# Scores of two groups in a row in the prompt's attention, and background matmuls spread between single key tiles

### What is the reference?

```python
def _block_attention(q, k, v):
    ...
    def one_block(q_blk):
        s = jnp.einsum("bqkgd,bskd->bkgqs", q_blk, k, preferred_element_type=jnp.float32) * scale
        p = jax.nn.softmax(s, axis=-1).astype(v.dtype)
        return jnp.einsum("bkgqs,bskd->bqkgd", p, v)
    ...
def _mixer_layer(x, ln_w, w_in, q_norm, k_norm, w_f, b_f, w_out):
    h = _rmsnorm(x, ln_w)
    proj = jnp.einsum("bsd,de->bse", h, w_in)
    q, k, v, g_a, u_f, g_f = jnp.split(proj, SPLITS, axis=-1)
    q = _apply_rope(_rmsnorm(q.reshape(B, S, N_Q_HEADS, HEAD_DIM), q_norm), cos, sin)
    k = _apply_rope(_rmsnorm(k.reshape(B, S, N_KV_HEADS, HEAD_DIM), k_norm), cos, sin)
    y_attn = _block_attention(q, k, v) * jax.nn.silu(g_a)
    y_four = _fourier_mix(u_f, w_f, b_f) * jax.nn.silu(g_f)
    y = jnp.concatenate([y_attn, y_four], axis=-1)
    return x + jnp.einsum("bse,ed->bsd", y, w_out)
```

### What does the change do?

The entry A is split into S (scores of a group), E (its exponential), V (the values of one unit), F and G (the end of a pair of heads). During the prompt's attention groups go in cycles of two: the scores of groups i + 2 and i + 3 are made in a row, then the values of groups i and i + 1. Background entries get their places by unit and not by group, and stand behind each unit's values. In the sample's attention scores and values alternate as before, and the background entries of two groups stand behind units of the second. The numbers in AFTER are distances, now in units. The end of a pair of heads is one reciprocal and two wide products, of which the first releases the accumulator and the second is made one unit later. The transform's inputs y1b and mtb have one buffer where they had two. One more group is made before the background starts. The mapping of scores to banks is the same for groups of two.

```diff
 AFTER = {
-    "tg": lambda x: [(x[1:], 4)],
-    "eg": lambda x: [(("tg",) + x[1:], 2)],
...
+    "tg": lambda x: [(x[1:], 9)],
+    "eg": lambda x: [(("tg",) + x[1:], 5)],
...
+class Attention:
...
+    def upto(self, s, e):
+        while self.s <= min(s, NG - 1) or self.e <= min(e, NG - 1):
+            if self.s <= min(s, NG - 1):
+                self.plan.append(("S", self.s))
+                self.s += 1
+            else:
+                self.plan.append(("E", self.e))
+                self.e += 1
+
+    def unit(self, u):
+        C, hp, kt = u
+        self.plan.append(("V", UNIT_NO[u]))
+        if self.late:
+            self.plan.append(self.late.pop())
+        if kt == nkt(C) - 1:
+            self.plan.append(("F", C, hp))
+            self.late = [("G", C, hp)]
...
+    def cycle(self, i, burst, at):
+        pair_ = [g for g in (i, i + 1) if g < NG]
+        held = []
...
+        for g in pair_:
+            if not burst:
+                self.upto(g + 2, g + 1)
+            elif g == i:
+                self.upto(i + 3, i + 1)
+                self.upto(i + 3, i + 2)
+            else:
+                self.upto(i + 3, i + 3)
+            for u in GROUPS[g]:
...
+                self.unit(u)
+                held += at.pop(UNIT_NO[u], [])
+                if burst or g > i or g == NG - 1:
+                    self.plan += held
+                    held = []
...
-        c, span = 0.0, hi - lo - 6
...
+        c, span = 0.0, hi - lo - 12
...
-            now = lo + 3 + int(c / tot * span)
+            now = lo + 6 + int(c / tot * span)
...
-    for i in range(NG):
-        if i >= N_EARLY:
-            plan.append(("A", i))
-        for at in bg:
-            plan += at.get(i, [])
+    for i in range(N_EARLY, NG, 2):
+        att.cycle(i, GROUPS[i][0][0] < NC_P, at)
...
-    mtb = [get((2, 512), BF16) for _ in range(2)]
-    y1b = [get((2, 512), BF16) for _ in range(2)]
+    mtb = get((2, 512), BF16)
+    y1b = get((2, 512), BF16)
...
-        def finalize(C, hp):
+        def gated(C, hp):
...
             e.reciprocal(rcp, a4[:, :, 64]).then_inc(S["rc"], 1)
-            e.wait_ge(S["rc"], H + 1)
...
-            for t in range(2):
-                for ab in range(2):
-                    c0 = ab * 256 + hp * 64
-                    ins = e.scalar_tensor_tensor(yb2[:, t, c0:c0 + 64], acc(H, t, ab)[:, 0:64], rcp[:, t * 2 + ab:t * 2 + ab + 1],
-                                                 sga[C % 2][:, t, c0:c0 + 64], ALU.mult, ALU.mult)
-            ins.then_inc(S["y"], 1)
+            e.tensor_tensor(acs.rearrange("p (t ab) d -> p t ab d", t=2),
+                            bank(ACC + H % N_ACC)[:, 0:260].rearrange("p (t ab d) -> p t ab d", t=2, d=65)[:, :, :, 0:64],
+                            sga[C % 2].rearrange("p t (ab c) -> p t ab c", ab=2)[:, :, :, hp * 64:(hp + 1) * 64],
+                            ALU.mult).then_inc(S["ac"], 1)
+
+        def divided(C, hp):
...
+            e.tensor_tensor(yb2.rearrange("p t (ab c) -> p t ab c", ab=2)[:, :, :, hp * 64:(hp + 1) * 64],
+                            acs.rearrange("p (t ab) d -> p t ab d", t=2),
+                            rcp.rearrange("p (t ab) -> p t ab", t=2).unsqueeze(3).to_broadcast([128, 2, 2, 64]),
+                            ALU.mult).then_inc(S["y"], 1)
...
-                if C >= 2:
-                    e.wait_ge(S["fxm"], 4 * (C - 1))
+                if C:
+                    e.wait_ge(S["fxm"], 4 * C)
```

More of the change, by code:

```diff
@@ L110 @@
 ACC = sum(SIZES)
-BG = list(range(ACC + 2, 8))
+N_ACC = 2
+BG = list(range(ACC + N_ACC, 8))
 UNITS = [(C, hp, kt) for C in range(NCH) for hp in range(4) for kt in range(nkt(C))]
@@ L255, in merge @@
     return [x for _, _, _, x in both]
-EARLY = {32: [0, 1, 2, 3], 33: [4, 5, 6, 7, 8]}
-N_EARLY = 9
+EARLY = {32: [0, 1, 2, 3], 33: [4, 5, 6, 7, 8, 9]}
+N_EARLY = 10
 NEEDED_BY = {"h": "tr", "kn": "kt", "qn": "qt", "eg": "fo"}
@@ L319 @@
 AFTER = {
-    "tg": lambda x: [(x[1:], 4)],
-    "eg": lambda x: [(("tg",) + x[1:], 2)],
-    "qn": lambda x: [(("qq", x[1]), 3)],
-    "kn": lambda x: [(("kq", x[1]), 3)],
-    "of": lambda x: [(("os", x[1]), 2)],
+    "tg": lambda x: [(x[1:], 9)],
+    "eg": lambda x: [(("tg",) + x[1:], 5)],
+    "qn": lambda x: [(("qq", x[1]), 7)],
+    "kn": lambda x: [(("kq", x[1]), 7)],
+    "of": lambda x: [(("os", x[1]), 5)],
 }
@@ L335, with __init__, single @@
 }
+class Attention:
+    def __init__(self, plan):
+        self.plan, self.s, self.e, self.late = plan, 0, 0, []
+    def upto(self, s, e):
[14 more added lines that the diff above has]
+            self.late = [("G", C, hp)]
+    def single(self, i):
+        self.upto(i + 2, i + 1)
+        for u in GROUPS[i]:
+            self.unit(u)
+    def cycle(self, i, burst, at):
+        pair_ = [g for g in (i, i + 1) if g < NG]
+        held = []
+        starts = [u for g in pair_ for u in GROUPS[g] if u[2] == 0]
+        for g in pair_:
[7 more added lines that the diff above has]
+            for u in GROUPS[g]:
+                if N_ACC == 1 and starts and u == starts[-1]:
+                    rest = [n for gg in pair_ for v in GROUPS[gg] for n in [UNIT_NO[v]] if n >= UNIT_NO[u]]
+                    self.plan += held + [x for n in rest for x in at.pop(n, [])]
+                    held = []
+                self.unit(u)
+                held += at.pop(UNIT_NO[u], [])
+                if burst or g > i or g == NG - 1:
+                    self.plan += held
+                    held = []
+        assert not held
 def make_plan():
@@ L346, in make_plan @@
     side_first, side_its, side_last = pass1(NP, NT)
-    plan += last[:2] + side_first[:8] + [("A", i) for i in EARLY[NP]] + last[2:3] + side_first[8:]
-    plan += [("A", i) for i in EARLY[NP + 1]] + last[3:]
+    att = Attention(plan)
+    plan += last[:2] + side_first[:8]
+    for i in EARLY[NP]:
+        att.single(i)
+    plan += last[2:3] + side_first[8:]
+    for i in EARLY[NP + 1]:
+        att.single(i)
+    plan += last[3:]
     side = [x for it in side_its for x in it] + side_last
@@ L359, in make_plan @@
         c += cost(x)
-    bg = []
+    at = {}
     for C in range(NCH):
         m = inside_long(beside_long(merge(window(C), sides[C])) if C < NC_P else window(C))
-        lo, hi = GROUP_OF[C, 0, 0], GROUP_OF[C, 3, nkt(C) - 1]
+        lo, hi = UNIT_NO[C, 0, 0], UNIT_NO[C, 3, nkt(C) - 1]
         tot = float(sum(cost(x) for x in m))
         if C == 0:
-            lo = max(0, N_EARLY - 3)
-        c, span = 0.0, hi - lo - 6
-        at, done = {}, {}
+            lo = UNIT_NO[GROUPS[N_EARLY][0]] - 6
+        c, span = 0.0, hi - lo - 12
+        done = {}
         for x in m:
-            now = lo + 3 + int(c / tot * span)
+            now = lo + 6 + int(c / tot * span)
             if x[0] in AFTER:
@@ L375, in make_plan @@
             c += cost(x)
-        bg.append(at)
-    for i in range(NG):
-        if i >= N_EARLY:
-            plan.append(("A", i))
-        for at in bg:
-            plan += at.get(i, [])
-    plan += tail(NCH - 1)
+    for i in range(N_EARLY, NG, 2):
+        att.cycle(i, GROUPS[i][0][0] < NC_P, at)
+    assert not at
+    plan += att.late + tail(NCH - 1)
     return plan
@@ L428 @@
 NX, NX_EARLY = 4, 8
+NPT = 3
 PLAN, XSLOT, XBEFORE = place_loads(make_plan(), NX, NX_EARLY)
@@ L448 @@
 for _i, _x in enumerate(PLAN):
-    if _x[0] == "A" and len(_banks) == 8:
+    if _x[0] == "S" and len(_banks) == 8:
         PRE_USE = dict(LAST_USE)
@@ L534, in build @@
     st = contextlib.ExitStack()
-    ARENA_BYTES = 207 * 1024
+    ARENA_BYTES = 212736
     arena = st.enter_context(nc.sbuf_tensor("arena", [128, ARENA_BYTES // 4], F32))
@@ L556, in build @@
              "ksq kss kms krs kn kr ktm kT qm qx qsq qss qms qrs qn qr qtm qT gam gc th gs gfm fxm xT fom fo "
-             "gtm gt zm z qk ex pv rc y ytm yTa om ra bn osq oss oms ors yo").split()
+             "gtm gt zm z qk ex pv ac rc y ytm yTa om ra bn osq oss oms ors yo").split()
     S = {n: st.enter_context(nc.semaphore(n)) for n in names}
@@ L610, in build @@
     th = [get((512,), F32) for _ in range(2)]
-    pT = [get((512 * max(SIZES),), BF16) for _ in range(3)]
+    pT = [get((512 * SIZES[n % 2],), BF16) for n in range(NPT)]
+    acs = get((4, 64), F32)
     yb2 = get((2, 512), BF16)
@@ L627, in acc @@
     def acc(H, t, ab):
-        return bank(ACC + H % 2)[:, (t * 2 + ab) * 65:(t * 2 + ab + 1) * 65]
+        return bank(ACC + H % N_ACC)[:, (t * 2 + ab) * 65:(t * 2 + ab + 1) * 65]
     def piece(i, u, ab, sz):
-        return S_BASE[i % 2] + (ab * sz + u) // 2, (u % 2) * 256
+        return S_BASE[i % 2] + (ab * sz + u) // 2, (ab * sz + u) % 2 * 256
     def job(T):
@@ L675, in scores, with values @@
             ins.then_inc(S["qk"], 1)
-        def values(i):
+        def values(n):
+            C, hp, kt = UNITS[n]
+            H = 4 * C + hp
+            i = GROUP_OF[C, hp, kt]
             g = GROUPS[i]
[L680 to L694, removed]
-                for t in range(2):
```

(72 more changed lines are left out.)

### What does the profiler show before the change?

The page is one execution under the profiler, slowest core; times in us unless marked ns, Lnnn a source line. Parts: engine busy times, 40 slices in busy tenths (PEclk is TensorE's granted clock), DMA queues, the critical chain, the costliest instruction groups (busy, mean ns, idle before and its releaser), DMA issues.

```text
span 2405.8 us, 83106 instructions; the slowest of 8 cores (2397.0 to 2405.8 us)
## 1 busy us (share of the span) xinstructions
PE 2224.2 (92%) x30224; PEld 1192.7 (50%) x30224; DVE 1156.8 (48%) x2866; ACT 2108.9 (88%) x2337; POOL 649.1 (27%) x1065
## 2 busy tenths in 40 slices
PE   5988799999999999999999999999999999999997
PEld 3544445555455554555555545555555555555553
DVE  3774576666766667666675643132323232323213
ACT  3647688888888888888888999999999999999996
POOL 3781343233432344223442322020202020202000
PEclk9998899999999999999999999999999999999998
DMA  8944222222212222222212210101010101010100
GB/s 263 317 147 133 87 85 67 99 85 77 68 57 87 84 77 68 67 85 86 77 61 73 77 49 21 37 21 37 20 38 20 38 20 38 20 38 20 37 2 37
DMA packets 81573, 169.44 MB, mean 70 GB/s; under 512 B 15776, under 2 KB 36000, under 8 KB 81184
## 3 DMA queue, kind: packets, MB, share of 16 engines
q1 hardware_dynamic: 81184, 164.12, 20.8%
HBM read 120.04 MB, written 44.04 MB: 68 GB/s over the span
## 4 chain that ended last, share of the span: by engine, by line
PE 56%; ACT 25%; issue 7%; DVE 5%; POOL 4%; DMA 1%; SPq 1%; ACTq 0%; DVEq 0%; POOLq 0%
ACT arena L862 24%; PE psum L699 18%; PE psum L673 18%; PE psum L847 4%; PE psum L799 3%; PE psum L810 3%; PE psum L785 2%; PE psum L744 2%; ACT arena L897 1%; DMA ysp<-arena 1%; PE psum L752 1%; PE psum L820 1%; PE psum L719 1%; PE psum L829 1%; DVE arena L1093 1%
## 5 line engine op out<-in xcount | busy, mean ns | idle before, releaser
L862 ACT ACTIVATE arena<-psum 128x1024 bf16<-128x1024 f32 x2048 | 1986.0, 1055 | 180.0 <-PE psum L673 129.1
L673 PE MATMUL psum<-arena 64*128 64x256 bf16 x8192 | 815.3, 275 | 91.7 <-ACT arena L862 83.7
L699 PE MATMUL psum<-arena 128*128 128x65 bf16 x16384 | 880.8, 196 | 1.5 <-ACT arena L862 0.7
L699 PEld LDWEIGHTS psum<-arena 128*128 128x128 bf16 x16384 | 629.3, 98 | 442.0 <-issue 441.8
L673 PEld LDWEIGHTS psum<-arena 64*128 64x128 bf16 x8192 | 256.6, 94 | 577.5 <-issue 554.2
L847 PE MATMUL psum<-arena 128*128 128x512 bf16 x768 | 247.3, 382 | 6.7 <-DVE arena L1093 5.4
L1180 POOL TENSOR_SCALAR arena<-arena 128x1 f32<-128x1 f32 x96 | 20.2, 211 | 546.9 <-DVE arena L965 507.9
L1073 DVE COPY arena<-psum 128x512 f32<-128x512 f32 x96 | 66.0, 688 | 153.0 <-PE psum L810 104.3
L1202 POOL TENSOR_SCALAR arena<-arena 128x8 f32<-128x8 f32 x48 | 9.6, 200 | 471.0 <-DVE arena L1048 468.7
L799 PE MATMUL psum<-arena 128*128 128x512 bf16 x384 | 126.1, 382 | 6.1 <-DVE arena L1093 6.1
L785 PE MATMUL psum<-arena 128*128 128x512 bf16 x384 | 123.9, 381 | 4.6 <-DMA arena<-hts 4.6
(11 more groups left out here) (88 smaller groups left out, 2358.3 us busy)
## 6 DMA issues: line engine op xcount, KB each, us to landing
arena<-xs SPq DMA_DIRECT2D x80, 512.0 KB, 3.6
arena<-xp SPq DMA_DIRECT2D x64, 512.0 KB, 4.8
yp<-arena SPq DMA_DIRECT2D x32, 512.0 KB, 2.9
hts<-arena SPq DMA_DIRECT2D x48, 256.0 KB, 4.9
arena<-hts SPq DMA_DIRECT2D x24, 512.0 KB, 3.7
arena<-w_in SPq DMA_DIRECT2D x32, 256.0 KB, 7.3
yo<-arena SPq DMA_DIRECT2D x16, 512.0 KB, 2.6
arena<-mt SPq DMA_DIRECT2D x24, 256.0 KB, 4.2
```

What stands on the lines that cost most here:

```text
L673: ins = e.matmul(bank(b)[:, o:o + 256], kT[jb][64 * ab:64 * ab + 64, kt * 128:(kt + 1) * 128], qT[C % 2][64 * ab:64 * ab + 64, hp, :], sta ...
L699: ins = e.matmul(acc(H, t, ab), pT[i % 3][:, o:o + 128], vx[jb][:, kt, ab, :], start=(kt == 0 and t == 0 and ab == 0), stop=(kt == nkt(C) ...
L862: e.activation(pT[i % 3][:, 0:512 * len(g)], bank(S_BASE[i % 2], len(g)), AF.Exp, scale=0.125).then_inc(S["ex"], 1)
```

### How long did it take before?

| | |
|---|---|
| time, median of 3 runs | 2404.35 us (lowest 2403.4) |
| profiled execution, time | 2407.3 us |
| its span on the slowest core | 2405.8 us |
| PE busy (matmuls) | 2224.2 us, 92% |
| ACT busy | 2108.9 us, 88% |
| DVE busy | 1156.8 us, 48% |
| POOL busy | 649.1 us, 27% |
| exponentials, L862 | 2,048, together 1986.0 us |
| scores, L673; values, L699 | 815.3 us; 880.8 us |

### What was expected?

TensorE was taken to bound the prompt's attention, ScalarE the sample stage. TensorE's 2.10 us per pair became 2.25 with waits, plus about 0.03: 1.14 per group, 0.045 to 0.055 x 1,014, about 50 us saved: 2,353 us, range 2,312 to 2,396.

### What happened to the run time?

Slower: a run takes 2.2% more time than it did.

The changed kernel takes 2458.9 us where the kernel before takes 2406.7: ratio 1.022, 95% interval [1.0209, 1.0231], so about 52 us slower (medians; the 2406.7 is from more executions than the 2404.35 above). The forecast was 2,353 us. Some executions of a program on all eight cores are disturbed and longer, whatever the kernel; every number from here on is of an undisturbed one.

A forecast was written before the change was run, and what follows sets the result against it.

The forecast's parts named there:

- TensorE sets the pace of the prompt's attention: Prompt's attention, about 300 to 1,370 us: TensorE limits, one group per 1.18 us, losing 15 us in 700 to ScalarE.
- TensorE's own time for two groups falls from 2.37 us to 2.16 by the bursts, and to 2.10 once all of its waits are taken off: Prompt's attention: TensorE's work per two groups drops from 2.37 to about 2.16 us, or 2.10 without its waits.
- Entry and exit of the scores cost 0.10 us each, and a burst halves both: Prompt's attention: 0.10 us gaps before and after scores; two groups' scores in a row take one entry and one exit.
- The wait of the second scores is 0.15 us, and uneven background adds 0.03: Prompt's attention: bank free at 2.61, TensorE there at 2.31; half of 0.30 us remains, uneven background and tanh add 0.03.
- The signal alone: Prompt's attention: estimated 0.1 us of signalling from the second exponential's end at 2.51 until its bank is free at 2.61.
- The sample's attention stays with ScalarE, and nothing is added there: Sample stage: ScalarE stays the limit at 0.94 us per exponential; no change in time was counted.
- The other way round: Prompt's attention: every burst waits, waits outgrow the 0.1 us gain by 0.03 per group, 2,435 us; slower by over 2%: 0.04.
- The wider operations at the end of a pair of heads and the single transform buffer lie off the path: Final operations of a head pair and transform buffer: both lie off the path; no time was counted for them.

### Why was the prediction wrong?

The forecast was 50 us faster; the kernel became 52 us slower. The mechanism on either side was named: scores of two groups in a row (a burst; a group is the 1,024 columns of one exponential) save TensorE changes between kinds of matmul, and the second scores wait for the exponential just before. The wait, as a total, was sized about right. The saving was sized more than twice too large, and the sample's attention was put at nothing.

**Main cause.** The second scores of a burst need the two PSUM banks that the exponential just before still reads, and TensorE loses more by waiting for it than a burst saves. Making the bursts costs 28 of the 52 us: with single scores again and all else as changed, the prompt's attention took 1249.4 us where it took 1277.6, and the kernel 2432.7 and 2436.5 us. Another 14.5 us came in the sample's attention, and 8.5 in the prompt's from the rest of the change. What the bursts save and what they lose shows when each exponential of the prompt is cut to half of its columns, in both kernels, so that TensorE hardly waits for ScalarE there:

```
prompt's attention, us     exponentials whole   halved   difference
kernel before                    1240.9         1224.5      16.4
changed kernel                   1277.6         1178.1      99.5
change                            +36.7          -46.4
```

The changed kernel is 46 us faster where TensorE hardly waits for exponentials. Whole exponentials cost it 99 us, where they cost the kernel before 16. On one core 280 of 416 bursts waited 0.05 us or more, and in 275 of them the second scores began 0.144 us, give or take 0.001, after the end of the exponential just before. No run gave the scores a third pair of banks, so the dependence is shown by these start times and by the halved exponentials, not by its removal.

The start times of TensorE's matmuls show where the time goes. Each entry below is the time from the starts of such matmuls to the next start, us per group, in the prompt's attention of one core:

```
                                         scores  values  background  sum
kernel before                             0.329   0.316    0.542     1.188
changed kernel                            0.395   0.323    0.510     1.228
kernel before, exponentials halved        0.327   0.302    0.542     1.170
changed kernel, exponentials halved       0.287   0.336    0.506     1.128
```

With the exponentials halved a burst does what was hoped in kind: scores take 0.040 and background 0.036 us less per group. At full length the scores of the changed kernel take 0.108 us more per group than with halved exponentials, 0.22 us per burst.

Against the forecast, per two groups:

```
us per two groups                                    forecast  measured
TensorE without waits for ScalarE, kernel before       2.31      2.34
TensorE without waits for ScalarE, changed kernel      2.10      2.26
waits for ScalarE and unevenness, changed kernel       0.18      0.20
sum, changed kernel                                    2.28      2.46
```

The 2.31 is the forecast's 2.37 less the 0.06 us of waits that it took off. The measured values of the first two rows are those with halved exponentials, which still hold TensorE's waits for VectorE.

Step by step:

- *TensorE sets the pace of the prompt's attention.* Right for the kernel before: with ScalarE's work there cut in half it gained only 16 us.
- *TensorE's own time for two groups falls from 2.37 us to 2.16 by the bursts, and to 2.10 once all of its waits are taken off.* This is the step that failed. With halved exponentials two groups took 2.26 us in the changed kernel and 2.34 in the kernel before, a saving of 0.08 us where 0.21 was forecast; that is 0.16 of the 0.18 us by which the sum was too low. One reason is in the waits for VectorE, which the sum took off too: with halved exponentials they are 52 us of 950 in the changed kernel, some 0.12 us per two groups, against 21 us, some 0.05, in the kernel before.
- *Entry and exit of the scores cost 0.10 us each, and a burst halves both.* Right in kind: where a background matmul of 512 columns is followed by scores the next start comes after 0.31 us in place of 0.215, and the last scores are followed by values after 0.20 in place of 0.11. The Trainium skill, TensorEngine Tiling (Array Packing), section Tiling Modes, says that a change of tiling mode drains the engine; the traces agree, with about 0.1 us each way. The size was too high: 0.21 us per two groups was forecast, the scores and the background with halved exponentials show 0.15. Nearly half of that was lost again, since the time behind values grew by 0.034 us per group, about what the longer waits for VectorE come to. Whether the bursts or another part of the change makes these longer is not shown.
- *The wait of the second scores is 0.15 us, and uneven background adds 0.03.* As a total nearly right: 0.18 against 0.20. The wait itself was sized too small. It measured 0.22 us per burst. The signal alone was put at 0.1 us and took 0.144. Of the 416 bursts of groups 192 to 1,023 on one core 136 waited less than 0.05 us and 186 waited 0.2 us or more: the background behind a burst is not even, so a short cycle leaves TensorE waiting, and a long one gives nothing back.
- *TensorE's clock* was not in the sum. In the last 13 of the prompt's 16 chunks (a chunk is 256 queries, 64 groups) it is at 1.2 GHz for 10.7 us in the kernel before and for 43.5 us in the changed one (means over the eight cores). Nearly every time it falls within the first 5 us of a chunk:

```profile
825.00:829.00 4.00, 2.41 (x45) 1.48 (x44) 1.21 (x4) 3.77 (x5) 0.00 (x0) 0.97 0.50 176
829.00:832.50 3.50, 2.84 (x28) 1.81 (x30) 1.44 (x4) 2.45 (x3) 0.74 (x2) 0.50 0.77 236
```

These are two stretches of the changed kernel, from 825 and from 829 us (busy us and instructions of PE, PEld, DVE, ACT and POOL, then TensorE's clock). There is no background at a chunk's start and ScalarE is the limit. TensorE is busy 2.41 of the first 4 us, at a granted clock of 0.97, and in the 3.5 us behind them its clock is at 0.50. The Trainium skill, TensorE: Matmul & The Clock Gate, section "A second HAM failure mode: psum-queue depth-cycling", tells of a kernel in which short idle times between groups of matmuls made the clock swing; this trace is in line with it, with waits of at most 1.2 us. Over the eight cores there are 104 such chunks. Those of the changed kernel in which the clock stayed high (16) took 77.16 us, all of them 78.51; in the kernel before 75.76 and 75.93; without the bursts 76.09 and 76.60. Times 16 chunks, some 19 us of the prompt's 37 go with the lower clock, 13 of them with the bursts; the waits themselves and the rest of the change are the other part. This split compares chunks of the same runs; no run held the clock fixed, so it is read off, not proven. With the exponentials halved the time at 1.2 GHz falls to 7.7 us in the changed kernel, so it comes with TensorE's waiting for ScalarE. It is not made by the bursts at the chunk ends: with single scores there, 47.4 us remained. Nor is it the bursts' alone: without any of them it was 27.3 us. Why bursts in the middle of a chunk make it more frequent at the next chunk's start stays open.
- *The sample's attention stays with ScalarE, and nothing is added there.* ScalarE stayed the limit, but 14.5 us were added, and the forecast had put them at nothing: the background of two groups is held and set between and behind the second group's units, and scores then come late. With the background put back behind each group the stage took 960.8 us where the changed kernel took 977.2. The changed kernel's timeline near 1,706 us:

```profile
1705.75 0.39 PE L737 MATMUL psum<-arena 64*128 64x256 bf16 x4
1706.08 0.30 PE L766 MATMUL psum<-arena 128*128 128x65 bf16 x4
1706.21 0.38 PE L874 MATMUL psum<-arena 128*128 128x256 bf16 x2
1706.43 0.29 PE L766 MATMUL psum<-arena 128*128 128x65 bf16 x4
1706.56 0.38 PE L874 MATMUL psum<-arena 128*128 128x256 bf16 x2
1706.87 0.39 PE L737 MATMUL psum<-arena 64*128 64x256 bf16 x4
```

Here the next scores start 1.12 us after the last ones (705.75 and 706.87), while exponentials could start every 0.904 us there. In one chunk of 128 groups 23 exponentials of the changed kernel start 1.00 to 1.10 us after the one before; with the background behind each group it is 5. A view of waits hardly shows this, since ScalarE's idle time before exponentials stays at a few us (5.7 of 930 in the changed kernel); the pitch of their starts does.
- *The other way round* was named: every burst waits, the waits outgrow the gain by 0.03 us a group, and the kernel takes 2,435 us. In the prompt's attention the kernel lost 0.036 us a group, though a third of the bursts did not wait. A loss of over 2% had been given a chance of 1 in 25, and the sample's 14.5 us came on top.
- *The wider operations at the end of a pair of heads and the single transform buffer lie off the path.* Not quite: with them and the places by unit alone, the kernel took 2418.8 us, 11 more than before.

**What else was tested.** The background between single key tiles is not the cause: put behind whole groups, with bursts kept, the kernel took 2457.6 us. Nor is the number of buffers for the exponentials' results: with four in place of three it took 2455.5. With neither bursts nor spread background, and the sample's background behind each group, it took 2418.8 us, 0.46% over the kernel before. The prompt's attention was 14.7 us longer there and the sample's 1.9 us shorter. These 11 us are the rest of the change and were not taken apart. Two things go with them: TensorE was at 1.2 GHz for 28.2 us where it was 10.7, and the tanh of the gates (0.64 us of ScalarE) comes two exponentials later in that run (three in the changed kernel), within a chunk's first groups, where ScalarE has no slack. The last four groups of a chunk and the first four of the next took 9.16 us together in that run, 8.48 in the kernel before; 0.68 us for each of 16 chunks is 11 us. That the tanh is the cause is not shown.

### What carries over to other kernels?

Batching work of one kind saves switches on one engine, but with two buffers the second item of a batch needs the buffer that the partner is using at that moment: write down, for each item of the batch, who must have finished what, and take the whole cycle of the two engines and not the busy one alone. The forecast did this and was wrong all the same, because it took the saving at its full price. So measure the saving by itself: make the partner's work shorter on trial in both versions, as here with halved exponentials. That tells what the change is worth where nothing is awaited (46 us) apart from what the dependence takes (99 us, where it took 16 before), and the two decide. And do not take off the waits for a third engine, here VectorE, as if they went with the switches. When a stage is limited by an engine without gaps, look at the pitch of its instructions for lateness, not at its idle time, and keep filler work of the other engines spread evenly over the cycles: held back for every second one it cost 14.5 us here.

### What did the runs show of the hardware?

- Between alternating kinds of matmul (64-partition scores, 128-partition values) TensorE loses about 0.10 us in each direction, also where nothing is awaited (next start after 0.31 in place of 0.215 us, and after 0.20 in place of 0.11).
- From the end of an exponential to the start of the scores that waited for it it took 0.144 us, and from the start of the first scores to the start of an exponential that waited for them 0.55 us.
- Exponentials of 1,024 columns with their input ready start every 0.904 us, though one lasts 1.02 to 1.14 us in the profile.
- TensorE's clock went to 1.2 GHz behind a stretch in which it was busy 2.41 of 4 us, and between 350 and 1,440 us of the changed kernel no single wait of TensorE was above 1.2 us.
